# A third pair of gate and up buffers, and expert results scattered by token and choice

**Profile.** The page is one execution under the profiler, slowest core; times in us unless marked ns, Lnnn a source line. Parts: engine busy times, 40 slices in busy tenths (PEclk is TensorE's granted clock), DMA queues, the critical chain, the costliest instruction groups (busy, mean ns, idle before and its releaser), DMA issues. The chain is left out here.

```text
span 1490.8 us, 32049 instructions; the slowest of 8 cores (1472.0 to 1490.8 us)
## 1 busy us (share of the span) xinstructions
PE 1196.4 (80%) x11394; PEld 704.4 (47%) x11394; DVE 718.5 (48%) x1597; ACT 785.8 (53%) x1068; POOL 334.6 (22%) x410
## 2 busy tenths in 40 slices
PE   0799998999999889997877878699839999897400
PEld 0344444666666534443444444366534555565200
DVE  2476662556565641116473757146553333332277
ACT  1254435999999822128999999653402221221222
POOL 0233332111111101111111111011123233322260
PEclk9999998999999989997999999899958999999755
DMA  8543312777777625556767667542228899999597
GB/s 178 118 128 101 98 57 36 88 94 85 89 93 89 78 40 68 71 71 86 88 84 89 81 87 87 113 141 93 72 98 275 267 290 324 288 302 289 198 315 278
DMA packets 74990, 205.89 MB, mean 138 GB/s; under 512 B 11024, under 2 KB 18192, under 8 KB 68688
## 3 DMA queue, kind: packets, MB, share of 16 engines
q0 software_dynamic: 51104, 136.62, 49.5%
q1 hardware_dynamic: 23728, 67.17, 13.3%
HBM read 228.41 MB, written 84.41 MB: 210 GB/s over the span
## 5 line engine op out<-in xcount | busy, mean ns | idle before, releaser
L209 PE MATMUL pair<-s_QT,s_KT 64*128 64x256 bf16 (+1 forms) x2304 | 231.3, 276 | 51.4 <-ACT s_PTf L190 41.7
L190 ACT ACTIVATE s_PTf<-pair 128x1024 bf16<-128x1024 f32 (+1 forms) x288 | 263.2, 1040 | 10.2 <-PE pair L209 9.0
L190 ACT ACTIVATE s_PT<-pair 128x1024 bf16<-128x1024 f32 (+1 forms) x288 | 261.9, 1035 | 7.0 <-PE pair L209 6.5
L659 PE MATMUL bank<-s_V,s_PT 128*128 128x129 bf16 x2240 | 178.2, 222 | 6.1 <-DVE s_PT L200 5.7
L659 PEld LDWEIGHTS bank<-s_V,s_PT 128*128 128x128 bf16 x2240 | 128.6, 98 | 65.5 <-issue 64.9
L895 PE MATMUL bank<-s_Vp,s_PTf 128*128 128x65 bf16 x2240 | 125.0, 199 | 11.4 <-DVE s_PTf L200 8.9
L209 PEld LDWEIGHTS pair<-s_QT,s_KT 64*128 64x128 bf16 x2304 | 80.1, 94 | 114.0 <-issue 83.1
L895 PEld LDWEIGHTS bank<-s_Vp,s_PTf 128*128 128x128 bf16 x2240 | 89.7, 100 | 75.5 <-issue 75.2
L155 PE MATMUL bank<-s_Otok,s_hT 128*128 128x512 bf16 x512 | 122.2, 383 | 0.0
L1352 ACT ACTIVATE s_sg<-pair 128x288 f32<-128x288 f32 (+7 forms) x64 | 27.9, 445 | 138.8 <-PE pair L155 130.8
L1357 DVE TENSOR_TENSOR s_aT<-s_sg,pair 128x288 bf16<-128x288 f32 (+7 forms) x64 | 31.5, 496 | 127.2 <-PE pair L155 86.0
(11 more groups left out here) (218 smaller groups left out, 1878.0 us busy)
## 6 DMA issues: line engine op xcount, KB each, us to landing
ys_scratch<-s_ysb SPq DMA_DIRECT2D x36, 512.0 KB
s_Otok<-xb SPq DMA_DIRECT2D x32, 512.0 KB, 4.0
wg_scratch<-wg POOLq DMA_DIRECT2D x64, 256.0 KB, 5.2
wu_scratch<-wu POOLq DMA_DIRECT2D x64, 256.0 KB, 5.0
wd_scratch<-wd POOLq DMA_DIRECT2D x64, 256.0 KB, 5.3
s_xc<-xb SPq DMA_DIRECT2D x16, 512.0 KB, 3.7
out<-s_xgT SPq DMA_DIRECT2D x16, 512.0 KB, 8.8
hm_scratch<-s_hmb SPq DMA_DIRECT2D x16, 256.0 KB, 2.0
```

The costliest lines, as they stand in the source:

```text
L190: e.activation(out=PT[:, g % RING, :].rearrange("p (z n) -> p z n", z=2)[:, :, 0:n], in_=pairs[g % 2][:, :].rearrange("p (z n) -> p z n", ...
L209: mm = e.matmul(out=banks[2 * (g % 2) + z][:, k * 256:(k + 1) * 256 - q0], lhsT=KT[64 * z:64 * z + 64, st["d"], kb * 128:(kb + 1) * 128], ...
L659: mm = e.matmul(out=banks[4 + 2 * (u % 2) + z][:, q * 129:(q + 1) * 129], lhsT=PT[:, g % RING, at0:at0 + 128], rhs=V[:, st["kb"] + k, st[" ...
```

**Starting point.**

| quantity | value |
|---|---|
| time, median of 3 | 1500.84 us |
| time, lowest of 3 | 1499.04 us |
| the profiled execution's own time | 1492.41 us |
| its span on the slowest core (core 7) | 1490.8 us |
| spans of the eight cores | 1472.0 to 1490.8 us |
| TensorE busy | 1196.4 us (80%) |
| VectorE / ScalarE / GpSimd busy | 718.5 / 785.8 / 334.6 us |
| queue of GpSimd's transfers | 136.62 MB, 49.5% of 16 engines' span |
| hardware queue (SyncE's transfers) | 67.17 MB, 13.3% |
| HBM read / written | 228.41 / 84.41 MB |
| expert stage, 1120 to 1391 us: TensorE busy, transfers | 248.78 of 271 us, 92% of 16 engines, 287 GB/s |
| gather and final norm, 1403 to 1491 us: VectorE busy, transfers | 61.88 of 88 us, 87%, 288 GB/s |

**Task.**

```python
def _hier_moe(h, wg_r, bg_r, we_r, be_r, w_gate, w_up, w_down):
    g_probs = jax.nn.softmax((h @ wg_r) + bg_r, axis=-1)
    g_w, g_idx = lax.top_k(g_probs, 1)                      # one group of 4
    e_logits = ((h @ we_r) + be_r).reshape(-1, 4, 4)
    sel = jnp.take_along_axis(e_logits, g_idx[:, :, None], axis=1)[:, 0]
    top_v, top_i = lax.top_k(sel, 2)                        # two experts of that group
    weights = g_w * jax.nn.softmax(top_v, axis=-1)
    combine = jnp.sum(one_hot(g_idx * 4 + top_i, 16) * weights[:, :, None], axis=1)
    y = jnp.zeros_like(h)
    for e in range(16):
        a = jax.nn.silu(h @ w_gate[e]) * (h @ w_up[e])      # 1024 -> 512
        y = y + combine[:, e:e + 1] * (a @ w_down[e])       # 512 -> 1024
    return y

# x: (4, 4096, 1024) float32
h = _rmsnorm(x, norm_attn_g[0]); proj = h @ w_in[0]
x = x + concat(diff_attention(proj), forgetting_attention(proj)) @ w_out[0]
x = x + _hier_moe(_rmsnorm(x, norm_ffn_g[0]).reshape(-1, 1024), ...).reshape(x.shape)
return _rmsnorm(x, norm_final_g)
```

**Patch.** Gate and up weights have three buffers each where they had two, and GpSimd asks for those of rank r+1 where it asked for those of rank r, once the gate and up products of rank r-2 are done. The result rows of a tile are no longer stored by SyncE to the rows of its rank, but by GpSimd with an indirect transfer to row 2 x token + choice of a scratch of 4096 rows; those of rank r-3 are issued between the gate and up weights of rank r+1 and the down weights of rank r. Their staging tiles are eight where they were four, and lie in the buffer that held the attention output. Slots of a rank that hold no token get an index out of bounds, so that neither their token row is gathered nor their result stored; the four token tiles are cleared once beforehand. The second stage reads both results of a token with one plain transfer of 1 MB per 128 tokens, 16 in all, in place of 32 indirect ones of 512 KB, into six buffers of 1 MB where it had twelve of 512 KB. The steps that computed the gather positions are gone.

```diff
@@ -22,6 +22,7 @@
 NT = FIRST[NEXP]
 ROW = [sum(ROOM[:r]) for r in range(NEXP + 1)]
 NO_TILE = 999.0
+NYB = 8
 
 
 LAG = 3
@@ -113,12 +114,12 @@
     ustrict_d = din("ustrict", [128, 128], BF16)
     onesb_d = din("onesb", [128, 128], BF16)
     iota_d = din("iota", [128, 128], BF16)
-    rk_d = din("rk", [128, 354])
+    rk_d = din("rk", [128, 356])
     hm_d = nc.dram_tensor("hm_scratch", [2048, 1024], BF16).ap()
     wgb_d = nc.dram_tensor("wg_scratch", [2048, 4096], BF16).ap()
     wub_d = nc.dram_tensor("wu_scratch", [2048, 4096], BF16).ap()
     wdb_d = nc.dram_tensor("wd_scratch", [2048, 4096], BF16).ap()
-    ys_d = nc.dram_tensor("ys_scratch", [ROW[NEXP], 1024], F32).ap()
+    ys_d = nc.dram_tensor("ys_scratch", [4096, 1024], F32).ap()
     out = nc.dram_tensor("out", [2048, 1024], F32, kind="ExternalOutput").ap()
 
     with ExitStack() as es:
...
@@ -910,10 +912,9 @@
             ovf = sb(pc, "ovf", [128, 1], I32)
             w12 = sb(pc, "w12", [128, 2, 16], F32)
             posall = sb(pc, "posall", [128, 2, 16], F32)
-            pos = sb(pc, "pos", [128, 2, 16], I32)
             ids = sb(pc, "ids", [128, NT], I32)
+            yid = sb(pc, "yid", [128, NT], I32)
             widx = sb(pc, "widx", [128, 16], I32)
-            moved_by = sb(pc, "moved_by", [128, 16], F32)
             comb = sb(pc, "comb", [128, 16, 16], F32)
             junk = sb(pc, "junkc", [128, 1024], BF16)
             ssc = sb(pc, "ssc", [128, 16], F32)
...
@@ -989,7 +989,9 @@
                 table = ct("table", [128, 4, 128], BF16)
                 pick = ct("pick", [128, NT], BF16)
                 iota = ct("iota", [128, 128], BF16)
-                rk = ct("rk", [128, 354])
+                rk = ct("rk", [128, 356])
+                who_of = [rk[:, 354:355], rk[:, 355:356]]
+                empty = ct("empty", [128, NT])
                 pcol, weigh2, tkc = rk[:, 0:1], rk[:, 1:2], rk[:, 2:18]
                 tile_of, room_of, row_of = rk[:, 18:274].rearrange("p (r e) -> p r e", r=16), rk[:, 274:290], rk[:, 290:306]
                 e128, tie, iota16 = rk[:, 306:322], rk[:, 322:338], rk[:, 338:354]
@@ -1083,6 +1085,7 @@
                     @block.gpsimd
                     def _(e):
                         e.reg_mov(bcreg, 2047)
+                        e.reg_mov(bcreg_y, 4095)
                         for tk in range(16):
                             e.wait_ge(hm_ok, tk + 1)
                             if tk >= 4:
@@ -1147,7 +1150,9 @@
                                 e.wait_ge(tabled, m)
                             step(e.tensor_tensor(out=hit[:], in0=iota[:, 0:64].unsqueeze(1).broadcast_to([128, 8, 64]),
                                                  in1=q8.broadcast_to([128, 8, 64]), op=ALU.is_equal))
-                            e.tensor_scalar(out=who[:, :, 0:64], in0=hit[:], scalar1=pcol, scalar2=None, op0=ALU.mult)
+                            for c in range(2):
+                                e.tensor_scalar(out=who[:, 4 * c:4 * c + 4, 0:64], in0=hit[:, 4 * c:4 * c + 4, :], scalar1=who_of[c],
+                                                scalar2=None, op0=ALU.mult)
                             e.tensor_tensor(out=who[:].rearrange("p (k t) n -> p k t n", k=2)[:, :, :, 64:128],
                                             in0=hit[:].rearrange("p (k t) n -> p k t n", k=2),
                                             in1=tkc[:, t].unsqueeze(1).unsqueeze(3).broadcast_to([128, 2, 4, 64]), op=ALU.mult)
@@ -1178,14 +1183,14 @@
 
                         def room_left():
 
-                            for per_rho, out in ((room_of, over), (row_of, moved_by)):
-                                step(e.tensor_tensor(out=scr[:], in0=byrho[:], in1=per_rho.unsqueeze(2).broadcast_to([128, 16, 16]), op=ALU.mult))
-                                step(e.tensor_reduce(out=out[:], in_=scr[:].rearrange("p r e -> p e r"), axis=AX.X, op=ALU.add))
+                            step(e.tensor_tensor(out=scr[:], in0=byrho[:], in1=room_of.unsqueeze(2).broadcast_to([128, 16, 16]), op=ALU.mult))
+                            step(e.tensor_reduce(out=over[:], in_=scr[:].rearrange("p r e -> p e r"), axis=AX.X, op=ALU.add))
                             step(e.tensor_tensor(out=over[:], in0=count[:], in1=over[:], op=ALU.subtract))
                             step(e.tensor_reduce(out=cmax[:], in_=over[:], axis=AX.X, op=ALU.max))
                             step(e.tensor_scalar(out=ovf[:], in0=cmax[:], scalar1=0.0, scalar2=None, op0=ALU.is_gt))
-                            step(e.tensor_tensor(out=moved_by[:], in0=moved_by[:], in1=ebase[:, 0, :], op=ALU.subtract))
-
+
+                        for i in range(4):
+                            e.memset(xg[i][:], 0.0)
                         for tk in range(16):
                             e.wait_ge(x_in[tk % 2], 16 * (tk // 2 + 1))
                             for hf in range(2):
@@ -1215,7 +1220,10 @@
                         room_left()
                         keep_table(3)
                         e.wait_ge(picked, 1)
-                        e.tensor_copy(out=ids[:], in_=banks[2][:, 64:64 + NT])
+                        found = banks[2][:, 64:64 + NT]
+                        step(e.tensor_scalar(out=empty[:], in0=found, scalar1=0.0, scalar2=1.0e6, op0=ALU.is_equal, op1=ALU.mult))
+                        step(e.scalar_tensor_tensor(out=yid[:], in0=found, scalar=-1.0, in1=empty[:], op0=ALU.add, op1=ALU.add))
+                        e.tensor_scalar(out=ids[:], in0=yid[:], scalar1=1, scalar2=None, op0=ALU.logical_shift_right)
 
                     @block.tensor
                     def _(e):
@@ -1299,24 +1307,23 @@
 
 
             with ExitStack() as c2:
-                wgb = [wg0, sb(c2, "wgb1", [128, 8, 512], BF16)]
-                wub = [wu0, sb(c2, "wub1", [128, 8, 512], BF16)]
+                wgb = [wg0] + [sb(c2, "wgb%d" % i, [128, 8, 512], BF16) for i in (1, 2)]
+                wub = [wu0] + [sb(c2, "wub%d" % i, [128, 8, 512], BF16) for i in (1, 2)]
                 wdb = [sb(c2, "wdb%d" % i, [128, 4, 1024], BF16) for i in range(2)]
                 hmT = Otok[:].rearrange("p a b -> p (a b)").rearrange("p (c t) -> p c t", c=8)
                 aT = [sb(c2, "aT%d" % i, [128, 4, 512], BF16) for i in range(2)]
                 sg = [sb(c2, "sg%d" % i, [128, 512], F32) for i in range(2)]
                 xgT = [sb(c2, "xgT%d" % i, [128, 8, CAP], BF16) for i in range(2)]
-                ysb = [sb(c2, "ysb%d" % i, [128, 1024], F32) for i in range(4)]
+                ysb = [Otok[:, 2 * i:2 * i + 2, :].rearrange("p a b -> p (a b)").bitcast(F32) for i in range(NYB)]
                 ygl = []
                 for wb in wgb + wub + wdb:
-                    v = wb[:].rearrange("p a b -> p (a b)").bitcast(F32)
-                    ygl += [v[:, 0:1024], v[:, 1024:2048]]
-                NY = len(ygl)
+                    ygl.append(wb[:].rearrange("p a b -> p (a b)").bitcast(F32))
+                NY = 6
 
                 def sems_moe(pfx):
                     s = {n: sem(c2, pfx + n) for n in ("gated", "silued", "acted", "downed", "y_v", "y_a")}
                     for n in ("wg_in", "wu_in", "wd_in"):
-                        s[n] = [sem(c2, "%s%s%d" % (pfx, n, i)) for i in range(2)]
+                        s[n] = [sem(c2, "%s%s%d" % (pfx, n, i)) for i in range(2 if n == "wd_in" else 3)]
 
                     s["wg_in"][0], s["wu_in"][0] = w0_in
                     return s
@@ -1336,14 +1343,14 @@
                         e.wait_ge(s["downed"], 32 * (ex - 1))
                     e.dma_start(out=wdb[b2][:].rearrange("p a b -> p (a b)"), in_=wdb_d[rows, :]).then_inc(s["wd_in"][b2], 16)
 
-                def pe_gate_up(e, s, b2, ft, gq, n, rhs_of):
+                def pe_gate_up(e, s, wb, ft, gq, n, rhs_of):
                     bg, bu = (0, 1) if gq % 2 == 0 else (2, 3)
                     if gq >= 2:
                         e.wait_ge(s["silued"], gq - 1)
-                    mm_group(e, banks[bg][:, 0:n], [(wgb[b2][:, c, ft * 128:(ft + 1) * 128], rhs_of(c)) for c in range(8)]).then_inc(s["gated"], 1)
+                    mm_group(e, banks[bg][:, 0:n], [(wgb[wb][:, c, ft * 128:(ft + 1) * 128], rhs_of(c)) for c in range(8)]).then_inc(s["gated"], 1)
                     if gq >= 2:
                         e.wait_ge(s["acted"], gq - 1)
-                    mm_group(e, banks[bu][:, 0:n], [(wub[b2][:, c, ft * 128:(ft + 1) * 128], rhs_of(c)) for c in range(8)]).then_inc(s["gated"], 1)
+                    mm_group(e, banks[bu][:, 0:n], [(wub[wb][:, c, ft * 128:(ft + 1) * 128], rhs_of(c)) for c in range(8)]).then_inc(s["gated"], 1)
 
                 def act_silu(e, s, gq, n):
                     e.wait_ge(s["gated"], 2 * gq + 1)
@@ -1364,8 +1371,8 @@
                 diff_ok = sem(c2, "diff_ok")
                 rt_exp = sem(c2, "rt_exp")
                 fin_step = sem(c2, "fin_step")
-                pos_ok = sem(c2, "pos_ok")
```

(100 more changed lines are left out.)

**Effect.** Change in run time: -0.59%.

The changed kernel takes 0.9941 of the time of the kernel before (95% interval 0.9918 to 0.9963): medians of 1496.37 and 1502.05 us in twenty executions each. By the ratio that is 9 us, where 23 us were forecast. The median of all twenty lies above the forecast range of 1461 to 1493 us; that of the twelve which the ratio uses is 1490.2 us, near its upper end. The ratios and mean spans leave out executions in which one die (cores 0 to 3 or 4 to 7) ran at a lower clock, or which took over 1.5% longer than the fastest of their kernel; where only such an execution was profiled, the stage is given for its other die as well, by its cores.

What follows compares the result with a forecast made beforehand. The prediction took the expert stage as bound by transfers, with TensorE's waits for weights and the slow clock after them limiting the gain to 25 us; 20 + 4 - 1 = 23 us off 1500.8 gave 1478 us, range 1461 to 1493.

Steps and rivals of the forecast that it cites:

- the price of the token rows: Expert stage: token rows queue behind the next rank's weights; with last ranks near the transfer bound, 25 us became 20.
- the sum: Whole kernel: 20 us from the expert stage, plus 4, minus 1, makes 23 us off 1500.8 us.
- the slow clock: Expert stage: after each of five waits for weights TensorE's clock is at half for some microseconds, some 8 us together.
- the bound: Expert stage: TensorE's waits for weights and the slow clock after them limit the gain to 25 us.
- the standing still: Expert stage: TensorE stands still waiting for gate and up weights, 17 us.
- The third pair lets weights come earlier: Expert stage: the third buffer only moves weights earlier, into the stretch where transfers stand at 85%; no size of its own.
- 7.1 MB less are 24 us of transfers: Expert stage: skipping 1152 empty slots saves 4.7 MB of stores and 2.4 MB of gathered rows, 24 us at 297 GB/s.
- The last stage gains 3 us: Last stage: 4 us less from large transfers, 1 us more from the last rank's stores.
- The 4 us for large plain loads: Last stage: sixteen large transfers start faster than 32 indirect ones, 4 us less.
- this term: Last stage: the last rank's stores pass through GpSimd, which adds 1 us.
- One number for all cores: Whole kernel: one forecast time, 1478 us, with no term for differences between cores.
- The rival that the forecast named: Expert stage: scattered stores beside weights move at half rate, 56 us more, time about 1535 us; slower by over 2%: 0.04.

**Why the prediction was wrong.**

The forecast was 1478 us (1461 to 1493), 23 us less than before. Measured was a ratio of 0.9941 (0.9918 to 0.9963), some 9 us less. The step that failed is the price of the token rows that queue behind weights, 5 us together with the late ranks. The main cause shown: with a third pair of buffers the gate and up weights of a rank (2 MB), the stores of an earlier rank and 1 MB of down weights are issued ahead of the rank's token rows, and TensorE then waits for 128 token rows where it had waited for weights. With the token rows issued ahead of the weights (and six token tiles for four) these waits are gone, and the expert stage takes 253.2 us on the better die where it took 267.9. The mean core's span is then 25.6 us below that of the kernel before on the same chip, while six tiles without the new order give 15.5 us. So the order holds back some 10 us of the mean core. In the time, which is the slowest core's, it is 0.9894 (0.9838 to 0.9949) against 0.9941, some 7 us, and these two intervals overlap.

That is not the whole of the shortfall. In the mean of eight cores the expert stage gained 12.9 us where 20 were forecast, the last stage 1 where 3 were, and the slowest core moved some 6 us further from the mean, for which the sum had no term. That makes 8 of the 9 us measured.

Point by point:

1. *The stage is bound by transfers and by TensorE's waits for weights and the slow clock after them, 25 us at most: the mechanism right, the bound too low.* No wait for gate or up weights is left after the change. With the token rows ahead, TensorE is busy 40.00 of 40 us in four stretches on end, and the stage takes 253.2 us on cores 4 to 7, 31 us less than before. TensorE's idle time in it falls from 31.4 to 10.1 us on cores 4 to 7, and its busy time from 253.0 to 243.2 us with the same products, while its mean granted clock goes from 0.96 to 1.00 of full speed. So the slow clock was worth 10 us rather than 8, and the standing still 21 rather than 17.
2. *The token rows queue behind weights, priced with the late ranks at 5 us together: this step failed.* On the better die of the changed kernel the price was 14.7 us of the stage (267.9 against 253.2). Of these, 7 us are there at the start: rank 0's down products begin 38.0 us after the first gather instead of 31.2, since the rows for rank 1 stood behind rank 1's own weights, which TensorE cannot use before the rows are there. In the late ranks TensorE waits 4.7 to 7.1 us for token rows. They do not land more slowly there than in the kernel before (on one core the median from issue to landing is 10.8 us, and was 12.7); they are issued too late for weights that now come early. By the Trainium skill, page "DMA: Bandwidth & Descriptors", section "Two DMAs through the same engine are not ordered", descriptors within one queue of a transfer engine start in order. The trace agrees for rank 1's gathers, which landed 4.6 to 6.7 us after their issue before the change, 8.3 to 11.9 us after it behind 2 MB of weights, and 3.5 to 6.5 us when issued ahead of them.
3. *The third pair lets weights come earlier, as a gain: wrong in this setting.* With the third pair as the only change the kernel takes 1.0005 (0.9956 to 1.0054) of the time before: on one core 21.9 us of waits for weights became 21.1 us of waits for token rows, beside those at the start of the stage. The whole change without the third pair takes 0.9888 (0.9853 to 0.9922), and its mean core 1466.5 us, 6 to 7 us less than with it. The waits for weights were a real cost, but without the third pair they fell from between 15.7 and 23.0 us to between 1.0 and 4.3 us. Fewer bytes and the moved stores have both a part in that. With the stores moved and all the bytes of before, 9.4 to 14.2 us were left; fewer bytes with two pairs and the stores of before were not run.
4. *7.1 MB less are 24 us of transfers: right as transfer time, mis-sized as a reason.* Gathering and storing the empty slots again costs 9 us of the expert stage (280.9 against 271.8 us). The rest most likely fell where the transfer engines had room, as from 1160 to 1200 us, where 63% were in use on one core.
5. *The last stage gains 3 us: about 1 us in the mean.* From the start of the last down products to the end a core takes 93.1 us instead of 94.2. The 4 us for large plain loads came: the part from the first load took 81.0 us where the gathers had taken 85.0. But the last stores, scattered in GpSimd's queue, let the first load start 12 us after the last down products began instead of 9, so this term was 3 us and not 1.
6. *One number for all cores: a term that the sum lacked.* In twelve executions of the changed kernel one die lay 10 us behind the other (1479.0 against 1469.0 us), and the slowest core 15.6 us above the mean; in the kernel before it was 9.7 to 9.8 us in three comparisons. In the profile the better die gained 17.2 us of stage, and the other 8.8 us. Long executions also became more common: of the executions recorded core by core, 11 of 54 of the five kernels with scattered stores took over 1.5% more than their kernel's fastest at an ordinary clock, and 2 of 53 of the three kernels without. The same stores issued by GpSimd as plain transfers showed no such lag (slowest core 7.5 us above the mean). So it comes with the scattered stores or with what goes with them; how is not settled.

That the better die's 17.2 us came close to the 20 us forecast is luck: the bound was too low by 6 us and the price of the token rows too low by 10.

The rival that the forecast named, stores at half the rate, did not come: transfers moved 314 GB/s in the late ranks. Another trap is the part ahead of the change. In these two profiles the router stage begins at 952.4 us before and at 957.6 us after in the mean of eight cores, with the same code ahead of it. In the seven other profiles it began between 951.9 and 958.4 us, whatever they changed. A difference of two whole spans hides that; the stage's own length does not.

**What to carry to other kernels.**

When a trace shows waits for bulk loads, another buffer for them helps only if what is small and needed sooner does not stand behind them: look for what would be waited for next. Write down the order in one queue as a timetable of when each transfer is needed, and put small gathers ahead of the megabytes. Price a removed byte only where the transfers were the last thing waited for. And look at the spread of the cores beside their mean, since the slowest one is the time.

**What the runs showed of the hardware that was not expected.**

- Indirect stores to scattered rows of 4 KB went with waits of VectorE and ScalarE, always on the cores of one die in a profile, ended by nothing that the trace records: 10 to 62 us of the two engines together on each core of that die in the profiles of three kernels, 8 to 98 us in those of two others. The three kernels without them showed 0 to 8 us. The cause was not found.
- Moving stores out of SyncE's queue into GpSimd's did not lengthen the stage they run in: 284.4 against 284.7 us, with two pairs of weights and the bytes of before. The mean core still took 1489.3 against 1482.9 us; in the one profile 3 us of that lie behind the stage, where the loads begin 12 us after the last down products instead of 9. By the Trainium skill, page "DMA: Bandwidth & Descriptors", section "SWDGE vs HWDGE vs iDMA", each transfer engine has several queues, GpSimd's transfers and SyncE's feed different ones, and it takes turns between them. No trace here shows the turns.
- The transfer engines can be 98% busy at 323 GB/s while TensorE waits for nothing, and 96% busy at 314 GB/s while it waits: the share alone does not tell whether transfers hold the kernel.
